# Rotating queries and keys by transfers between partitions instead of a TensorE product

### What is the reference?

```python
def rotate_half(a):
    a1, a2 = jnp.split(a, 2, axis=-1)
    return jnp.concatenate([-a2, a1], axis=-1)

def apply_axial_rope(x, cos, sin):
    xr, xc = jnp.split(x, 2, axis=-1)
    rot = jnp.concatenate([rotate_half(xr), rotate_half(xc)], axis=-1)
    return x * cos + rot * sin

# in first_block
h = rmsnorm(x, g_norm1[l]) * (1.0 + sc1) + sh1
proj = h @ w_in[l]
q, k, v, z = jnp.split(proj, [...], axis=-1)
q = rmsnorm(q.reshape(B, S, N_Q_HEADS, HEAD_DIM), g_q[l])
k = rmsnorm(k.reshape(B, S, N_KV_HEADS, HEAD_DIM), g_k[l])
q = apply_axial_rope(q, cos, sin)
k = apply_axial_rope(k, cos, sin)
...
attn = block_attention(q, k, v)
```

### Which lines change?

The first projection's columns, the gains and the tables are laid out so that within each head the two halves of a rotation lie 32 partitions apart. The sign goes into the sine table. The product with the permutation matrix goes, with its matrix; four transfers of 32 partitions by 1024 elements each, on the sync engine's queue, put the exchanged tile into a buffer that held the input before. VectorE's sine product reads that buffer instead of PSUM.

```diff
+ROTATED = (2, 3, 2)
+
+def partner(n):
+    return 2 * n
...
         def qk_tail(p, n):
-            y, s = 18 + 2 * (p % 2), 19 + 2 * (p % 2)
+            s = 19 + 2 * (p % 2)
             self.empties(p % 2, ("square", n), ("scaled", n))
             yield
             self.sums([s], [("square", n)], 2, 2, ("in", n))
-            self.consts()
-            self.wait_ge(*K.at("scaled", n))
-            for h in (0, 1):
-                self.bank_free(6 + h)
-                t = self.op.matmul(K.bank(6 + h), K.c_perm, K.w(y)[:, HALF[h]], start=True,
-                                   stop=True)
-            t.then_inc(*self.done("rotated", n))
-            self.empties(3, ("sined", n))
             yield
             self.spread(22, 2, ("in", n), [("normed", n)])
...
             self.copy_out(16, 2, 22, ("in", n))
             self.wait_ge(*K.at("rotated", n))
             self.wait_ge(*K.at("rope", 1))
-            self.op.tensor_tensor(s, K.ps[3][:, :], SIN, ALU.mult).then_inc(*self.done("sined", n))
+            self.op.tensor_tensor(s, w(partner(n)), SIN, ALU.mult).then_inc(*self.done("sined", n))
...
     def project1(self):
         K = self.K

+        def rotated(p, n):
+            yield
+            y, r = K.w(18 + 2 * (p % 2)), K.w(partner(n))
+            self.wait_ge(*K.at("scaled", n))
+            self.wait_ge(*K.at("norm1", "y", 7, 1))
+            for a in range(0, 128, 32):
+                self.op.dma_start(r[a:a + 32, :], y[a ^ 32:(a ^ 32) + 32, :]
+                                  ).then_inc(*self.lands("rotated%d" % (p % 2), "rotated", n))
+            yield
...
+            if n < 5:
+                self.tail(rotated(p, n), ROTATED[min(p, 2)])
...
-    wmap = {"in": w_in[0], ...
+    paired = np.arange(64).reshape(2, 2, 16).transpose(1, 0, 2).reshape(64)
+    turned = (np.arange(10)[:, None] * 64 + paired[None, :]).reshape(640)
+    w_in_first = np.concatenate([np.asarray(w_in[0])[:, turned], np.asarray(w_in[0])[:, 640:]], 1)
+    wmap = {"in": w_in_first, ...
...
-    ang = np.concatenate([ar, ar, ac, ac], 1).T
-    ang = np.concatenate([ang, ang], 0)
-    rope = np.stack([np.cos(ang), np.sin(ang)]).astype(f)
+    ang = np.concatenate([ar, ac, ar, ac], 1).T
+    sign = np.repeat(np.array([-1.0, 1.0], f), 32)[:, None]
+    rope = np.stack([np.tile(np.cos(ang), (2, 1)), np.tile(sign * np.sin(ang), (2, 1))]).astype(f)
```

More of the change, by code:

```diff
@@ L136, in small @@
             return t
-        self.cst = small("cst", 7 * 128)
+        self.cst = small("cst", 6 * 128)
         self.par = small("par", NPAR)
@@ L149, in __init__ @@
         self.sm_of = {}
-        self.c_id, self.c_one, self.c_bd, self.c_perm, self.c_last, self.c_mask, self.mask01 = (
-            self.cst[:, 128 * i:128 * i + 128] for i in range(7))
+        self.c_id, self.c_one, self.c_bd, self.c_last, self.c_mask, self.mask01 = (
+            self.cst[:, 128 * i:128 * i + 128] for i in range(6))
         self.eps, self.eps64, self.onev = (self.rcol[:, j:j + 1] for j in range(3))
@@ L4253, in cols @@
         return np.ascontiguousarray(np.asarray(v).reshape(-1, 128).T)
-    wmap = {"in": w_in[0], "out": w_out[0], "up": w_up[0], "bs": w_branch_ssm_2[0],
+    paired = np.arange(64).reshape(2, 2, 16).transpose(1, 0, 2).reshape(64)
+    turned = (np.arange(10)[:, None] * 64 + paired[None, :]).reshape(640)
+    w_in_first = np.concatenate([np.asarray(w_in[0])[:, turned], np.asarray(w_in[0])[:, 640:]], 1)
+    wmap = {"in": w_in_first, "out": w_out[0], "up": w_up[0], "bs": w_branch_ssm_2[0],
             "ba": w_branch_att_2[0], "out2": w_out_2[0]}
@@ L4295, in layout @@
     put("gpost", cols(post_norm_g_2[0]))
-    put("gq", np.tile(g_q[0], 2)[:, None])
-    put("gk", np.tile(g_k[0], 2)[:, None])
+    put("gq", np.tile(np.asarray(g_q[0])[paired], 2)[:, None])
+    put("gk", np.tile(np.asarray(g_k[0])[paired], 2)[:, None])
     put("gv", np.tile(g_tok_v[0], 2)[:, None])
@@ L4326, in constants @@
     i = np.arange(128)
-    cst = np.zeros((7, 128, 128), f)
+    cst = np.zeros((6, 128, 128), f)
     cst[0] = np.eye(128)
@@ L4330, in constants @@
     cst[2] = (i[:, None] // 64 == i[None, :] // 64)
[L4331 to L4339, removed]
+    cst[3, 127, :] = 1.0
+    cst[4] = (i[:, None] >= i[None, :])
+    cst[5] = (i[:, None] <= i[None, :])
+    cst = np.ascontiguousarray(cst.transpose(1, 0, 2).reshape(128, 768))
     t = np.arange(1024)
```

### What did one profiled run look like?

How to read it: one execution, slowest core, us unless ns; L and a number is a source line. 1 busy time by engine, 2 the same in 40 slices (tenths; PEclk the granted TensorE clock), 3 DMA queues, 4 the chain that set the end, 5 groups by cost and what they waited for, 6 DMA issues and landing times.

```text
span 2586.5 us, 32804 instructions
## 1 busy us (share of the span) xinstructions
PE 2510.2 (97%) x12818; PEld 2103.8 (81%) x12818; DVE 1618.7 (63%) x2541; ACT 1217.1 (47%) x1856; POOL 1135.5 (44%) x759
## 2 busy tenths in 40 slices
PE   5999999999999999999999999999999999999998
PEld 3788898877888888878788888888888888888886
DVE  7564998487555656675833366666776777754343
ACT  4343888344444443332533345544666666642132
POOL 0322544428787773444487334224332223325233
PEclk9999999999999999999999999999999999999999
DMA  6134001322221226553333322212111111157442
GB/s 274 66 108 145 1 1 66 114 79 93 90 82 74 90 102 238 185 175 106 109 109 119 122 74 80 92 66 98 58 50 63 61 58 50 58 208 272 150 183 98
DMA packets 84458, 275.81 MB, mean 107 GB/s; under 512 B 9392, under 2 KB 9520, under 8 KB 84304
## 3 DMA queue, kind: packets, MB, share of 16 engines
q1 hardware_dynamic: 84304, 273.71, 29.9%
HBM read 219.54 MB, written 54.13 MB: 106 GB/s over the span
## 4 chain that ended last, share of the span: by engine, by line
PE 77%; DVE 11%; ACT 5%; DMA 2%; issue 2%; POOL 1%; SPq 1%; DVEq 0%; ACTq 0%; POOLq 0%
PE ps L614 11%; PE ps L616 11%; PE ps L615 11%; PE ps L985 7%; PE ps L987 7%; PE ps L986 7%; PE ps L848 5%; PE ps L825 4%; PE ps L1042 2%; PE ps L806 2%; PE ps L807 2%; DVE wf L3055 2%; PE ps L1044 2%; PE ps L1043 2%; DVE wr L2397 1%
## 5 line engine op out<-in xcount | busy, mean ns | idle before, releaser
L3386 POOL TENSOR_TENSOR hl<-raw,hl 128x1024 fp32r<-128x1024 f32 x161 | 405.4, 2520 | 919.9 <-ACT hl L1401 919.7
L614 PE MATMUL ps<-ht,hl 128*128 128x512 f32 x1552 | 627.7, 404 | 16.6 <-DVE ht L2446 9.5
L616 PE MATMUL ps<-ht,hl 128*128 128x512 f32 x1552 | 608.3, 392 | 0.0
L615 PE MATMUL ps<-ht,hl 128*128 128x512 f32 x1552 | 607.4, 391 | 0.0
L614 PEld LDWEIGHTS ps<-ht,hl 128*128 128x128 f32 x1552 | 293.2, 189 | 78.1 <-DVE ht L2446 9.6
L616 PEld LDWEIGHTS ps<-ht,hl 128*128 128x128 f32 x1552 | 292.6, 189 | 63.8
L615 PEld LDWEIGHTS ps<-ht,hl 128*128 128x128 f32 x1552 | 293.3, 189 | 55.9 <-issue 1.4
L3462 POOL TENSOR_SCALAR wf<-wf,st 128x1024 f32<-128x1024 f32 (+1 forms) x192 | 168.9, 879 | 315.7 <-DVE st L2586 315.6
L1401 ACT ACTIVATE hl<-raw 128x1024 fp32r<-128x1024 f32 x163 | 171.5, 1054 | 176.1 <-PE ps L1044 67.0
L2386 DVE TENSOR_TENSOR ps<-ps,wf 128x512 f32<-128x512 f32 x116 | 80.8, 697 | 152.1 <-PE ps L987 151.9
L2600 DVE TENSOR_TENSOR wr<-ps,wr 128x512 fp32r<-128x512 f32 x192 | 101.0, 554 | 89.8 <-ACT wr L1657 87.3
(11 more groups left out here) (286 smaller groups left out, 5313.0 us busy)
## 6 DMA issues: line engine op xcount, KB each, us to landing
raw<-in_wst SPq DMA_DIRECT2D x243, 512.0 KB, 3.5
wf<-scratch_rows SPq DMA_DIRECT2D x32, 512.0 KB, 5.4
scratch_g<-wf SPq DMA_DIRECT2D x22, 512.0 KB, 2.6
wf<-scratch_g SPq DMA_DIRECT2D x44, 256.0 KB, 4.3
wf<-in_xT SPq DMA_DIRECT2D x16, 512.0 KB, 7.6
htf<-in_wst SPq DMA_DIRECT2D x16, 512.0 KB, 15.4
scratch_ys<-wr SPq DMA_DIRECT2D x16, 512.0 KB, 4.6
ht<-scratch_ys SPq DMA_DIRECT2D x32, 256.0 KB, 5.8
```

What stands on the lines that cost most here:

```text
L614: self.op.matmul(out, wh, xh[:, c], start=(j == 0), stop=False)
L615: self.op.matmul(out, wh, xl[:, c], start=False, stop=False)
L616: t = self.op.matmul(out, wl, xh[:, c], start=False, stop=(j == kt - 1))
L3386: self.op.tensor_tensor(K.hl[:, u * 2048 + 1024:u * 2048 + 2048], K.raw[:, i % 3 * 1024:(i % 3 + 1) * 1024], hi.bitcast(F32), ALU.subtract ...
```

### How fast was the old version?

| | |
|---|---|
| time, median of 3 | 2589.02 us (2587.35 to 2593.44) |
| profiled execution, span | 2586.5 us |
| TensorE busy | 2510.2 us (97%) |
| VectorE busy | 1618.7 us (63%) |
| ScalarE busy | 1217.1 us (47%) |
| GpSimd busy | 1135.5 us (44%) |
| share of TensorE in the chain that ended last | 77% |

### What was expected?

TensorE was taken to bound the kernel where the change acts. Removal gives at most 8.4 us; less 0.7, about 3 and 1.5, that was called some 3 to 4 us: 2585.0 us, range 2578.5 to 2592.5.

### Did it help?

The edit cost 0.71% of the run time.

| | before | after |
|---|---|---|
| time, median | 2588.18 us (4 runs) | 2609.78 us (4 runs, 2604.51 to 2611.13) |
| ratio | | 1.0071, 95% interval 1.0058 to 1.0085 |
| span of the profiled execution | 2586.5 us | 2609.3 us (its own time 2611.13 us) |
| TensorE busy | 2510.2 us (97%) | 2511.3 us (96%) |

What follows compares the result with a forecast made beforehand.

Steps and rivals of the forecast that it cites:

- The first tile: First tile's sums wait for the normalised tile at 86.20; that end moves up only about 0.7 us, so half that saving goes.
- Tiles 2 to 4: Sine and cosine products, normalisation and ScalarE's copies come 1 to 1.5 us later; about 1 us of each later saving returns.
- The first token tile's sums: After the last tile with a rotation: that tile's delay, 1.5 us, passes to the first token tile.
- The gain of the removed product: Five rotation products off TensorE: two at 1.4, one at 2.8, two at 1.4 us; 8.4 us at most.
- The way to a slower end that the prediction named: Transfers land 2 us later than estimated, waiting chains grow, TensorE falls to the lower clock: about 2594 us; slower had 0.19.

### Why was the prediction wrong?

The forecast was 2585.0 us, within 2578.5 to 2592.5; measured were 2609.78 us. The main cause is that the sine and cosine products wait for transfers that the sync queue issues late. With the same twenty transfers running but not waited for, the kernel took 2589.06 us, equal to before. With all of them moved ahead of the weight loads in the queue, and waited for, it took 2595.46 us. So about 14 of the 21.6 us lost go back when only the order in the sync queue changes. The forecast gave a slower kernel a chance of 0.19.

- **The first tile: the step that failed.** The prediction had the first tile's normalisation end some 0.7 us earlier, which took the transferred tile as there when needed. It looked at the queue only for the fourth tile. In the trace of the changed kernel the first two tiles' transfers stood behind a weight load that waited for GpSimd's split until 78.07 us, though the first tile was scaled at 72.75. The sine product started at 86.35 instead of 79.01 us, and TensorE paused for 12.49 us instead of 2.20. With the transfers of these two tiles alone ahead of that load the pause was 4.59 us and the time 2601.33 us.
- **Tiles 2 to 4: right mechanism, size too small.** The delay was put at 1 to 1.5 us. From the scaled tile to the sine product the fourth tile took 7.2 us, against 4.1 before, so the delay was 3.1 us: issues of 0.6 us each, 2.41 us for four, and a landing of up to 5.9 us with a weight load in flight. The first token tile's sums, to which 1.5 us of delay was to pass, paused for 6.3 us instead of 1.1. Ahead of the load the transfers landed in 2.2 to 2.4 us, and with all five tiles done so another 6 us were back.
- **The gain of the removed product was mis-sized.** It was put at 8.4 us, from the product's time on TensorE, less some 5 us given back, most of that because transfers would land late. With product and transfers both out, and the sine product on a PSUM operand as before, the kernel took 2586.91 us, ratio 0.9992 (0.9984 to 1.0001): only about 2 us, with no transfer to wait for. Counted from the first tile's sums, TensorE came 1.7 us earlier to the second tile's, whose operands came only 0.3 us earlier, and paused 3.6 instead of 2.2 us. From the first tile's sums to the first score product it was busy for 5.2 us less than before, not 8.4, because the products that stayed ran longer at the lower clock (mean granted clock 0.95 against 0.97), and idle for 2.1 us more, which leaves a gain of 3.0 us there.
- **A cost that was not foreseen: the sine product's operand.** It moved from PSUM to SBUF. With the product kept and only this operand moved the kernel took 2593.42 us, ratio 1.0014 (1.0006 to 1.0023), some 4 us. With neither product nor transfers the cost is smaller and less certain: 2591.15 us, ratio 1.0003 (0.9992 to 1.0013), with the operand in SBUF, against 2586.91 us, ratio 0.9992, in PSUM; in the stretch of the change alone the two profiled executions differ by 1.1 us.
- **The lower clock.** The way to a slower end that the prediction named, late transfers and then pauses long enough for the lower clock, is what happened, but it was priced at 2594 us. Between 76 and 101 us the granted clock was 0.70 after and 0.86 before, and from 165 to 236 us, behind the 6.3 us pause before the first token tile's sums, it was 0.93, against 0.98 for like work before. From the first tile's sums to the first score product TensorE was idle for 20.3 us more than before and busy for about as long (175.0 against 174.9 us). The same products without any transfer kept it busy for 5.8 us less (169.2 against 175.0 us), so an estimate of the lower clock's part is 6 us; none of the runs holds the clock fixed.

The forecast took each microsecond taken off TensorE as saved unless a successor must wait, and undersized those waits. In this stretch the chain through ScalarE, VectorE and GpSimd from one tile to the next was nearly as long as TensorE's own work: in the kernel before, the fourth tile's square was ready at 116.21 us and its sums started at 117.64, so there were 1.4 us of slack, and there the change put in more than it took out. The forecast's sum is also a little off in itself: 8.4 less 0.7, 3 and 1.5 is 3.2 us, or 2585.8 us from a kernel of 2589.02.

What is left of the loss with all transfers ahead, 6.8 us against before, is about that of the kernel that kept its product and only read the operand from SBUF (4.3 us; the difference is within what the intervals leave open, and in the stretch of the change the two took 183.2 and 183.4 us). So with the queue's order mended the exchange takes as long as the product did (4.2 against 4.1 us from scaled tile to sine product), and the removed work gains nothing: against the kernel with neither product nor transfers 4.3 us are still lost. Issuing from another engine's queue, and fewer, larger transfers, were not tried.

### What carries over to other kernels?

A transfer's cost is the time from its source being ready to its last byte, and that begins with everything that stands ahead of it in its queue, so ask for the first one as well as for one in the middle which wait each predecessor is in. Before an operation is taken off the busiest engine, look at how long its successor's operands leave it idle already: where it already pauses, an earlier arrival only lengthens the pause. Moving an operand of VectorE from PSUM to SBUF is a change of its own when VectorE and GpSimd run side by side.

### What was not expected of the hardware?

- A transfer of 32 partitions by 4 KB between two SBUF tiles held the sync queue for 0.59 us per issue (median of 20), a 512 KB weight load for 0.33 us (median of 15). Four small issues cost 2.4 us of queue time; in the first tile, with a load beside them, eight took 5.6 us.
- Such a transfer landed in 2.2 to 2.4 us where it was issued ahead of the weight load, and in up to 5.9 us beside a 512 KB load.
- VectorE products with two SBUF inputs and GpSimd work lengthen each other. With one input in PSUM VectorE's product took 1.23 us beside a GpSimd product of 2.40 us. With both in SBUF, VectorE starting first, the two took 1.22 and 3.43 us; with neither product nor transfers, where GpSimd had started first (78.82, for 2.84 us), the sine product started at 79.34 and took 3.41 us. The Trainium skill, page "SBUF — State Buffer", section "SBUF: two separate sides", says that a VectorE instruction with two SBUF inputs and a GpSimd one that reads SBUF contend for a shared port pair, which is an exclusive lock: the one that starts first has it for its whole instruction, and the other blocks. The traces agree: VectorE's product, started 0.04 us before GpSimd's, had 1.18 us still to run, and GpSimd's took 1.03 us longer than 2.40; where GpSimd was first, the sine product ended 1.09 us after it.
